# Cached pages: two rows per partition and an earlier first request in a hybrid decoder step

## What was changed

The first sequence's pages are asked for before the bias lines are written, as soon as their buffers have been read (values after the norm vectors were transposed, keys after the input was). A transfer of a page now takes its 128 rows as 64 pairs: two adjacent positions, 4 KB, go to one partition. The two pages of a block of 256 share a buffer, the even page on even partitions and the odd page on odd ones. A transposition now covers two pages of one kind instead of one page of both. Since positions lie elsewhere, the order of the score columns, and with it the table of biases for the last page, changes: it covers odd places of the last two slots, and the distant value is written everywhere first.

```diff
+    last = [PAST - PAGE + 32 * j + 2 * i + u for j in range(QUADS) for u in range(2) for i in range(16)]
...
-        hot = [bucket(PAST)] + [bucket(PAST + t - k) for k in range(PAST - PAGE, PAST)]
+        hot = [bucket(PAST)] + [bucket(PAST + t - k) for k in last]
...
-        kblocks = arena_k[:, :].rearrange("p (g k c i) -> p g k c i", g=NPG, k=2, i=32)
+        kblocks = arena_k[:, :].rearrange("p (n k u c i) -> p n k u c i", n=NBLK, k=2, u=2, i=32)
...
-        def kpage(g, kind):
-            return keys[:, g, kind * WID:kind * WID + WID]
+        def kslot(g, kind):
+            at = 2048 * (g // 2) + 1024 * kind + WID * (g % 2)
+            return arena_k[:, at:at + WID]
+
+        def held(page):
+
+            return slice(page % 2, P, 2)
+
+        def kpair(page, kind):
+            at = 2048 * (page // 2) + 1024 * kind
+            return arena_k[held(page), at:at + 1024]
+
+        def vpair(page, kind):
+            at = 4096 * kind + 1024 * (page // 2)
+            return arena_v[held(page), at:at + 1024]
...
-            sp.wait_ge(set_up, 5)
-            sp.dma_start(gonce[:, :], Gsb).then_inc(g_out, 16)
-            sp.wait_ge(g_out, 16)
-            sp.dma_start(gdram[:, :, :], gonce[:, :].unsqueeze(1).broadcast_to([HEADS, P, GW])).then_inc(g_out, 16)
...
-                return a[name][0].rearrange("g p h n -> g p (h n)")[bass.ds(pg, 1)].rearrange("o p n -> (o p) n")
+                return a[name][0].rearrange("g (p u) h n -> g p (u h n)", u=2)[bass.ds(pg, 1)].rearrange("o p n -> (o p) n")
...
-                for g in range(4 * half, 4 * half + 4):
+                for n in range(2 * half, 2 * half + 2):
                     for kind, name in enumerate(("cache_moba_k", "cache_diff_k")):
-                        sp.dma_start(kpage(g, kind), page(name, ids[g])).then_inc(k_in[g], 16)
+                        for g in (2 * n, 2 * n + 1):
+                            sp.dma_start(kpair(g, kind), page(name, ids[g])).then_inc(k_in[2 * n + kind], 16)
...
-                return kpage(g, kind) if b == LAST else vals[:, kind, g, :]
+                return kpair(g, kind) if b == LAST else vpair(g, kind)
...
             sp.wait_ge(pt_in, 16)
             ids = page_ids(0)
-            sp.wait_ge(tile_ready, 4)
+            sp.wait_ge(set_pe, 1)
             for kind in range(2):
                 v_pages(0, kind, range(NPG), ids)
-            sp.wait_ge(tile_ready, 8)
+            sp.wait_ge(x_turned, DT)
+            sp.wait_ge(diag_set, 3)
             for half in range(2):
                 load_k(0, half, ids)
+            sp.wait_ge(set_up, 5)
+            sp.dma_start(gonce[:, :], Gsb).then_inc(g_out, 16)
+            sp.wait_ge(g_out, 16)
+            sp.dma_start(gdram[:, :, :], gonce[:, :].unsqueeze(1).broadcast_to([HEADS, P, GW])).then_inc(g_out, 16)
...
-                                      kblocks[:, 4 * half:4 * half + 4, kind, 4 * q + m, :], start=(m == 0), stop=(m == 3))
+                                      kblocks[:, 2 * half:2 * half + 2, kind, :, 4 * q + m, :], start=(m == 0), stop=(m == 3))
...
-                            v = kpage(g + par, kind) if b == LAST else vals[:, kind, g + par, :]
+                            v = kslot(g + par, kind) if b == LAST else vals[:, kind, g + par, :]
...
-                near = bias_s[:, :, NPG - 1, :]
-                own(v.tensor_scalar(near, b6[:, :, 1:33], con[:, C_JQ:C_JQ + 1], None, ALU.mult))
+                own(v.tensor_copy(far, b6[:, :, 0]))
+                own(v.tensor_copy(bias_s[:, :, :, :], far.unsqueeze(2).unsqueeze(3).broadcast_to([P, 2, NPG, 32])))
+                near = bias_s[:, :, NPG - 2:NPG, :].rearrange("p k u (i e) -> p k u i e", e=2)[:, :, :, :, 1]
+
+                def hot_rows(j):
+                    return b6[:, :, 1 + 32 * j:33 + 32 * j].rearrange("p k (u i) -> p k u i", u=2)
+
+                own(v.tensor_scalar(near, hot_rows(0), con[:, C_JQ:C_JQ + 1], None, ALU.mult))
...
-                own(v.tensor_copy(far, b6[:, :, 0]))
-                v.tensor_copy(bias_s[:, :, 0:NPG - 1, :],
-                              far.unsqueeze(2).unsqueeze(3).broadcast_to([P, 2, NPG - 1, 32])).then_inc(set_up, 1)
```

More of the change, by code:

```diff
@@ L1278, in bias_lines @@
                 v.tensor_copy(ownb[:], b6[:, :, 129:161]).then_inc(set_up, 1)
-                near = bias_s[:, :, NPG - 1, :]
-                own(v.tensor_scalar(near, b6[:, :, 1:33], con[:, C_JQ:C_JQ + 1], None, ALU.mult))
+                own(v.tensor_copy(far, b6[:, :, 0]))
[4 more added lines that the diff above has]
+                own(v.tensor_scalar(near, hot_rows(0), con[:, C_JQ:C_JQ + 1], None, ALU.mult))
                 for j in range(1, QUADS):
-                    near_j = v.scalar_tensor_tensor(out=near, in0=b6[:, :, 1 + 32 * j:33 + 32 * j],
+                    near_j = v.scalar_tensor_tensor(out=near, in0=hot_rows(j),
                                                     scalar=con[:, C_JQ + j:C_JQ + j + 1], in1=near,
```

## The computation

```python
kp = pool_k[page_table].reshape(DB, P, N_HEADS_B, 2, HEAD_DIM)   # differential; P = 8 * 128 positions
vp = pool_v[page_table].reshape(DB, P, N_HEADS_B, 2 * HEAD_DIM)
...
kfull = pool_k[page_table[:, :nbp * ppb]].reshape(DB, nbp, MOBA_BLOCK, H, Dh)   # MoBA; blocks of 256 = two pages
kmean = kfull.astype(F32).mean(2)                  # the gate picks 3 of 4 blocks by the query's product with it
...
s_sel = einsum('bhqd,bhqnkd->bhqnk', qh, k_sel) * scale + bias_t[hi, t5_bucket(d_sel)]
p = softmax(concatenate([s_sel, s_own]))
```

## The kernel as it stood

| | us |
|---|---|
| median of 3 runs | 617.76 |
| lowest, highest | 614.51, 620.48 |
| span of the profiled execution | 616.7 |
| TensorE busy in it | 567.1 (92%) |
| VectorE busy | 393.9 (64%) |
| ScalarE busy | 245.4 (40%) |

### Profiler output for the unedited kernel

One profiled execution on the slowest core, in us unless ns is written; L12 is line 12 of the kernel. 1 busy time (PEld: TensorE's weight loads), 2 busy tenths in 40 slices (PEclk: granted clock), 3 DMA queues, 4 the chain that ended last, 5 costly groups with the idle time before them and its releaser, 6 DMA issues.

```text
span 616.7 us, 11654 instructions
## 1 busy us (share of the span) xinstructions
PE 567.1 (92%) x4426; PEld 483.2 (78%) x4426; DVE 393.9 (64%) x822; ACT 245.4 (40%) x537; POOL 62.1 (10%) x160
## 2 busy tenths in 40 slices
PE   5899989899999989879998997999999999799993
PEld 3899988676575665647576775999999999799993
DVE  4752476478686696866547435478788888744433
ACT  5553242433042131330440032475677666634321
POOL 1000002612112111210100000011111111100000
PEclk9999999899999999998999998899999999899997
DMA  8579994889999999999733564044565445273502
GB/s 291 149 254 376 372 303 144 290 284 345 379 380 384 379 383 381 379 385 348 274 102 137 192 217 137 1 137 136 173 202 170 136 145 171 62 231 123 183 1 77
DMA packets 107833, 142.06 MB, mean 230 GB/s; under 512 B 13181, under 2 KB 70665, under 8 KB 107788
## 3 DMA queue, kind: packets, MB, share of 16 engines
q1 hardware_dynamic: 58044, 87.22, 40.4%
q10 hardware_dynamic: 48976, 51.91, 25.5%
q0 software_dynamic: 768, 2.36, 1.2%
HBM read 137.50 MB, written 6.32 MB: 233 GB/s over the span
## 4 chain that ended last, share of the span: by engine, by line
PE 65%; DMA 11%; SPq 9%; DVE 7%; issue 3%; ACT 3%; DVEq 0%
PE ps L599 14%; PE ps L635 8%; PE ps L637 8%; PE ps L636 8%; DMA wbuf<-in_w_in 7%; SPq L463 5%; PE ps L943 4%; PE ps L945 4%; PE ps L944 4%; PE ps L774 3%; DMA arena_k<-in_cache_diff_k 3%; SPq L454 3%; PE ps L810 2%; SPq L446 2%; DVE arena_k L1303 2%
## 5 line engine op out<-in xcount | busy, mean ns | idle before, releaser
L635 PE MATMUL ps<-xhi,whi 128*128 128x288 f32 x328 | 97.2, 296 | 0.0
L636 PE MATMUL ps<-xlo,whi 128*128 128x288 f32 x328 | 96.9, 295 | 0.0
L637 PE MATMUL ps<-xhi,wlo 128*128 128x288 f32 x328 | 96.5, 294 | 0.0
L1303 DVE STREAM_TRANSPOSE arena_k<-arena_k 128x1024 f32<-128x1024 f32 x64 | 75.9, 1221 | 16.1 <-DMA arena_k<-in_cache_diff_k 16.1
L599 PE MATMUL ps<-hT,wbuf 128*128 128x288 f32 x256 | 67.9, 420 | 0.0
L637 PEld LDWEIGHTS ps<-xhi,wlo 128*128 128x128 f32 x328 | 61.8, 189 | 0.0
L636 PEld LDWEIGHTS ps<-xlo,whi 128*128 128x128 f32 x328 | 61.6, 188 | 0.0
L635 PEld LDWEIGHTS ps<-xhi,whi 128*128 128x128 f32 x328 | 61.5, 188 | 0.0
L599 PEld LDWEIGHTS ps<-hT,wbuf 128*128 128x128 f32 x256 | 48.9, 196 | 14.1 <-issue 1.8
L943 PE MATMUL ps<-fhi,dhi 128*128 128x288 f32 x176 | 53.3, 303 | 3.9 <-issue 3.9
L635 PE MATMUL ps<-xhi,phi 128*128 128x288 f32 x168 | 50.2, 299 | 2.9 <-DVE plo L1308 2.7
(11 more groups left out here) (246 smaller groups left out, 1130.1 us busy)
## 6 DMA issues: line engine op xcount, KB each, us to landing
arena_k<-in_cache_moba_k SPq DMA_DIRECT2D x64, 256.0 KB, 7.1
arena_k<-in_cache_diff_k SPq DMA_DIRECT2D x64, 256.0 KB, 9.0
wbuf<-in_w_up ACTq DMA_DIRECT2D x16, 1024.0 KB, 6.5
arena_v<-in_cache_moba_v SPq DMA_DIRECT2D x56, 256.0 KB, 8.4
arena_v<-in_cache_diff_v SPq DMA_DIRECT2D x56, 256.0 KB, 10.5
wbuf<-in_w_down ACTq DMA_DIRECT2D x8, 1408.0 KB, 6.3
wbuf<-in_w_in ACTq DMA_DIRECT2D x8, 1024.0 KB, 13.8
wbuf<-in_w_gate ACTq DMA_DIRECT2D x8, 1024.0 KB, 13.1
```

Source lines behind the costliest of these rows:

```text
L635: mm(ps[:, q, 0:TOK], high[:, k, :], xhi[:, k, :], start=(k == 0), stop=False)
L636: mm(ps[:, q, 0:TOK], high[:, k, :], xlo[:, k, :], start=False, stop=False)
L637: last = mm(ps[:, q, 0:TOK], low[:, k, :], xhi[:, k, :], start=False, stop=(k == DT - 1))
L1303: v.transpose(keys[:, g, :], keys[:, g, :]).then_inc(k_turned, 1)
```

## Timing with the edit

The edit cost 0.88% of the run time.

The change made the kernel slower by a little: 623.11 us (619.15 to 625.80) against 617.80 us, a ratio of 1.0088 with a 95% interval of 1.0065 to 1.011. The forecast was 608 us, in a range of 600 to 617 us.

The account below looks back on a forecast made before the run. The prediction took TensorE to set the time during the projections and full DMA engines to hold the loop of later sequences; 618 less 3 (earlier requests) less 7 (longer rows) is 608 us, between 600 and 617.

Parts of the forecast that it names:

- 3 us, at most 4: Before the loop, during weight projections: requesting the first sequence's 8 MB earlier gains 3 us, at most 4.
- the gap named: From 24 to 28 us only 7 GB/s move; the first sequence's 8 MB were to go there.
- The longer row does: In the later sequences' loop, 4 KB rows come 8 to 9% faster than 2 KB rows; taken as 7 us.
- by transfers alone: A 135 us loop set only by transfers would lose 11 us, about all of TensorE's idle time in it.
- The way to the other side: Transfers onto every second partition may run slower; 5% less rate costs the loop 7 us, against 3 gained early: 622 us.

Follow-up runs that it names:

- contiguous halves: Kernel before with only pages relaid: 4 KB rows, even page on partitions 0 to 63, odd on 64 to 127; 708.33 us, ratio 1.1474.

## Review

### Why the prediction was wrong

**The sign of the outcome.** The forecast was 608 us, 10 us faster; the kernel took 623.1 us and became 5.3 us slower. The main cause is the layout of page rows, 64 rows of 4 KB instead of 128 of 2 KB, and not the order of requests. The layout alone took 625.6 us against 616.6 (ratio 1.016), the order alone 613.9 us (0.9953). The layout costs in two places. With the first sequence's pages put back to 2 KB rows, the changed kernel went from a ratio of 1.0088 to 1.0020, which is 4.2 us; what is left between that and the order alone (1.0020 against 0.9953) is 4.1 us, the cost of the other seven sequences in the loop. By the intervals of the ratios each is uncertain by some 2 us, and single traces split the loss otherwise: against the order alone the changed kernel's projections end 6.9 us later, and seven turns of its loop take 3.3 us more. (Seven turns took 157.4 to 159.7 us in three traces with the longer rows, 154.1 and 156.9 us with plain ones.) The order gives back 2.9 us.

**"3 us, at most 4" for the earlier first request.** This term was right for the order alone, 2.9 us, though not by the gap named. At 380 GB/s the first sequence's 8 MB take 22 us, and the gap in the transfers was 4 us long; it stayed empty besides (4 GB/s instead of 7), as the first page request only went out at 27.6 us. The pages came some 13 to 15 us earlier all the same, and in the order-alone kernel TensorE was busy 30.00 of 30 us from 60 to 90 us. The first failed step is a term put at nothing: the forecast moved 8 MB of longer rows in among the weight blocks, and never asked what these rows do to the weights. While pages were in flight, a half block of weights landed 10.1 us or more after the one before it with page rows of 4 KB, and after 6.9 to 8.9 us with rows of 2 KB. In the changed kernel that made TensorE stand for 3.6 us at 61 to 64 us, and then run for 3 us at a granted clock of 0.50, a matmul every 0.24 instead of 0.13 us. The plainest pair is the one with the late order of before: with the layout alone the projections ended at 106.2 us instead of 101.7.

**"The longer row does", 8 to 9% more, worth 7 us in the loop.** The rate was put too high: when the pages were asked for fast enough they came at 400 GB/s against 382, so 5%, beside weight rows that stay short. The 11 us it was worth "by transfers alone" were called about all of TensorE's idle time in the loop; by the two windows given (4.0 us idle of 30) that time is nearer 18 us, by the window from 165 to 275 us 13 us. The second failed step is the one from the rate to the loop. The forecast left 4 of the 11 us to waits between engines and for the issuing queue together, and took an issue to cost what it had cost. The time of one issue of a key page went from a median of 0.33 and 0.38 us (kinds MoBA and differential) to 0.475 and 0.546 us. Before the change one sequence took the queue and the DMA engines 25.0 us; after it the queue alone needs 25.9 us, 21.3 us for 32 issues and 4.6 us for page numbers. The DMA share fell from 1.05 to 0.99 and the rate from 382 to 358 GB/s. With the page numbers read only once, the same rows came at 400 GB/s and seven turns of the loop took 150.5 us, against 157.4 in the changed kernel and 156.9 before the change. So 6.4 us of the 7 that had been forecast were there once the queue let them through, but in a kernel whose queue leaves out work that the two others do.

**The way to the other side: "transfers onto every second partition, in 64 pieces instead of 128, may run slower than the plain rows", 622 us.** The time is near the 623.1 us measured, but by luck, since the reason isn't right: with a queue that keeps up, 4 KB rows to every second partition come faster (400 GB/s) than plain rows (382 GB/s). It is the tidier choice, 64 partitions side by side, that is slow: 256 GB/s with full DMA engines, and 708.3 us.

**What stays open.** Why an issue of 64 rows of 4 KB takes longer than one of 128 rows of 2 KB isn't known; the step of two partitions is ruled out, since contiguous halves issued at a median of 0.494 and 0.547 us. That longer page rows win against the weights is shown by the times at which weights land; that this happens by turns between queues is inferred, and no trace shows it. How much of the early loss differs between executions is open too: with the page numbers read once, which changes nothing in the early requests, the projections ended 5.5 us earlier than in the changed kernel's trace. In this kernel's trace the page table had landed 2.7 us later, and the page requests fell behind a request for weights instead of ahead of it. The 4.2 us for the first sequence's rows come from ten timed runs of either kernel, but part of them may be this race and not the row length.

### What to carry to other kernels

A transfer has three prices: the time on the DMA engines, the time of its issue, and what it does to others that share the engines. A row twice as long improved only the first of them, by 5%. Before counting on a faster rate, add up one turn of the issuing queue, address readings included, with the issue time of the new shape, and set it against the time that the bytes need; and look at whose short rows travel beside the long ones, and how soon their consumer needs them.

### What the runs showed of the hardware

- A page of 256 KB as 64 rows of 4 KB took 0.475 to 0.546 us to issue, as 128 rows of 2 KB 0.33 to 0.38 us (medians, keys). For values, with the DMA engines full, the medians were 0.546 and 0.50 us.
- 64 rows of 4 KB to 64 adjacent partitions ran at 256 GB/s (269 in another kernel's trace) with the DMA engines full; to every second partition they ran at 400 GB/s. All three figures are of the window from 165 to 275 us.
- 1 MB in rows of 1 KB beside a stream of page rows landed every 6.9 to 8.9 us when those had 2 KB, and every 10.1 to 12.6 us when they had 4 KB.
- After a stop of 3.6 us TensorE ran 2.9 us at a granted clock of 0.50 (1.2 GHz), and then at 1.00 again.
